# Identity products ahead of the combine, and a first chunk combined by halves: one decoder layer on one Trainium2 core

## The chip, the core and the metric

The kernel runs on one core of one Trainium2 chip. The metric is the device time of one execution in microseconds (us). The core's engines are called by their short names: PE (TensorE, the matrix engine), DVE (VectorE), ACT (ScalarE), POOL (GpSimd) and SP (SyncE, which only starts transfers and waits).

## The reference, cut to what matters

The reference is one layer of a decoder: three token mixers, a normalisation, a mixture of experts, and a second normalisation. There are 512 prompt rows and 32 sample rows of 1024 columns, all in 32-bit floats. The change lies in the last step, in which each row takes the results of its two experts, weighted, and is normalised:

```
u2  = x * (1 + scale_f(c)) + shift_f(c)
moe = sum over the 2 chosen experts of weight * expert(u2)        # 16 experts in all
x   = LayerNorm(ALPHA * x + (1 + gate_f(c)) * moe, ln2_g, ln2_b)
```

## The kernel before, in words

Each engine has its own instruction list, written out by hand; engines meet only at semaphores (`wait_ge`, `then_inc`). The program up to the experts is not touched by the change. What follows is the end of the program.

**Experts.** The 16 experts are worked off one after the other on blocks of 128 gathered rows. For each block PE transposes the rows (L1330), multiplies by the first weights (`gate_up`, L1339), transposes the hidden values (L1348) and multiplies by the second weights (`down`, L1357: two halves of 512 columns, two products each). DVE copies the result out of PSUM (L2491), and SP stores it into a tensor in main memory, `expert_rows` (L484). A branch on `further` follows on every engine, for more blocks of rows when an expert is chosen by more than 128; in the profiled execution there are none.

**Rows back.** When the last three stores have landed, POOL starts ten indirect transfers, `rows_back` (L725). For each of the five chunks of rows (four of 128 rows, one of 32) they gather the results of the two chosen experts into the buffers `BK[c][0]` and `BK[c][1]`; each counts 16 on `back_got[c]`.

**Combine.** ACT has by then made ten diagonal matrices `dg` with the weights (L1719, semaphore `dg_ready`). For chunk c, PE waits for both gathers (`back_got[c]`) and forms weight times rows as a product with the diagonal matrix (L1397): four products, two halves `n` of 512 columns by two experts `k`. A half fills one bank of PSUM; chunk c has the banks 2*(c%3) and the next. `cmb_psum` tells DVE that a chunk is there. From chunk 3 on, PE also waits until DVE has read the banks that it writes again (`cmb_g`).

**Normalise.** DVE's `residual(c)` multiplies by the gate (L2521) and adds the layer's input (L2522, `ln2_sum`). ACT then takes the sum and the sum of squares of each row and a square root (L1723 to L1726, `ln2_sd`). DVE's `result_rows(c)` takes the reciprocal (L2527) and scales and shifts (L2356 and L2357, called from `normed`). SP stores the rows (L520). DVE runs these in a fixed order: residual(0), residual(1), result_rows(0), residual(2), result_rows(1), and so on up to result_rows(4).

The helper `do` makes DVE wait for the semaphore that the instruction counts up, so its operations stand one behind the other.

A product of 512 columns in 32-bit floats is one instruction in the program, and two records in the trace (with two weight loads). An older helper, `busy(n, bank)` (L1258 to L1261), issues n products of the identity matrix `ident` with the first 512 columns of the table of constants `C`; it is called five times during the routing, well ahead of the experts, 22 products in all.

Of the kernel before, what the change touches and what calls it, by code (L numbers as in the profile page):

```python
# [18 lines left out]
ALU = mybir.AluOpType  # L19
# [15 lines left out]
ALPHA = 2 ** 0.25  # L35
# [121 lines left out]
def program(nc, wstream, xT, cT, cst, vec, wgate, segm, wrt, wexp, ssd0, conv0, caug0, m0, pool0, pool_raw, xrows, rowv,  # L157
            y_out_rows, ssd_p, conv_p, cm_p, mm_p, pool_p, ssd_s, conv_s, cm_s, mm_s, pool_s, pool_old,
            u2rows, yrows, rowcopy):
    with ExitStack() as ctx:  # L160
        def sb(name, shape):
            return ctx.enter_context(nc.sbuf_tensor(name, shape, F32))

        def sem(name):
            return ctx.enter_context(nc.semaphore(name))

        C = sb("C", [P, NCST])
# [19 lines left out]
        PS = ctx.enter_context(nc.psum_tensor("PS", [P, 8, 512], F32))  # L187

        def cc(name, rows=P):
            a, w = CST[name]  # L190
            return C[0:rows, a:a + w]
# [5 lines left out]
        ident, one, mean = cc("ident"), cc("one"), cc("mean")  # L197
# [18 lines left out]
        def s0t(g, j):  # L216

            tile, at = (0, j * 512) if g == 0 else (8, j * 512) if j < 4 else (28, (j - 4) * 512)
            return proj[:, tile:min(tile + 8, 32), :].rearrange("p a t -> p (a t)")[:, at:at + 512]
# [67 lines left out]
        BK = [[pf[:, (2 * c + k) * 1024:(2 * c + k + 1) * 1024] for k in range(2)] for c in range(5)]  # L287

        uf, gf, mf = (t[:].rearrange("p a t -> p (a t)") for t in (uT, G, merged))
        res = [uf[:, c * 1024:(c + 1) * 1024] for c in range(4)] + [gf[0:32, 2048:3072]]  # L290
# [6 lines left out]
        rows_p = [work[:, 5120 + i * 1024:6144 + i * 1024] for i in range(3)] + [mf[:, 0:1024]]  # L297
        rows_s = [gsf[0:32, 0:1024], pf[0:32, 15360:16384], pf[0:32, 16384:17408], mf[0:32, 1024:2048]]
# [10 lines left out]
        def banks(b, n):  # L309
            return PS[:, b:b + n, :].rearrange("p b f -> p (b f)")  # L310
# [37 lines left out]
        def out_quarter(name, i, h, m):  # L348
# [8 lines left out]
        dve_step, act_step = sem("dve_step"), sem("act_step")  # L357
# [41 lines left out]
        cmb_psum, cmb_g, dg_ready, first_done, ln2_sum, ln2_sd, y_done = (  # L399
            sem(n) for n in ("cmb_psum", "cmb_g", "dg_ready", "first_done", "ln2_sum", "ln2_sd", "y_done"))  # L400
# [334 lines left out]
        def _(pe):  # L735
            mm = nc.tensor.matmul
# [132 lines left out]
            for kt in range(KT):  # L869
                pe.wait_ge(u_ready, kt + 1)  # L870
                for h in range(2):
                    last = mm(PS[0:68, 4 + h, 0:HALF], wg[:, kt, :], uT[:, kt, h * HALF:(h + 1) * HALF],
                              start=kt == 0, stop=kt == KT - 1)
# [110 lines left out]
            L, cols = NT - TP, slice(TP, NT)  # L984
# [9 lines left out]
            for g in range(2):  # L994
                last = mm(PS[0:L, 6, 256 + g * L:256 + (g + 1) * L], xs[:, 8 + g, :], xsC[:, g, :],
                          start=True, stop=True)
# [3 lines left out]
            for h in range(16):  # L1000
                mm(banks(4, 2)[0:L, h * 64:(h + 1) * 64], Es[0:L, h * L:(h + 1) * L], xdt[0:L, h * 64:(h + 1) * 64],
                   start=True, stop=True)
# [3 lines left out]
            for g in range(2):  # L1006
                for q in range(2):
                    for r in range(4):
                        j = 4 * q + r
                        last = mm(PS[32 * r:32 * r + 32, 6 + g, :], CTm[:, (g * NSEQ + j) * 32:(g * NSEQ + j) * 32 + 32],  # L1010
                                  s0t(g, j), start=q == 0, stop=q == 1, tile_position=(0, 32 * r))
# [3 lines left out]
            for i in range(8):  # L1015
                last = mm(PS[:, 4, i * L:(i + 1) * L], ytok[:, i * P:(i + 1) * P], cc("fold"), start=True, stop=True)
# [25 lines left out]
            for n, (name, i) in enumerate(QKV_BLOCKS):  # L1042
                fast_block(name, i, uT)
                if n == 1:
                    pe.wait_ge(sq_added, KT - 1)
                    for h in range(2):
                        last = mm(PS[:, 5 + h, 0:HALF], mean, SQ[0][:, h * HALF:(h + 1) * HALF], start=True, stop=True)
# [104 lines left out]
            L, cols = NT - TP, slice(TP, NT)  # L1152
# [160 lines left out]
            for n in range(10):  # L1313
                c, k = n // 2, n % 2
                if k == 0:
                    pe.wait_ge(oh_ready, 1)
                last = mm(PS[:, 6, 288:288 + NB], oh[:, c, k, :], ids[:, c, k, :], start=n == 0, stop=n == 9)
# [69 lines left out]
                run_blocks(NE, NB)  # L1387

            pe.wait_ge(dg_ready, 10)
            for c, (t0, L) in enumerate(CHUNKS):  # L1390
                b = 2 * (c % 3)
                pe.wait_ge(back_got[c], 32)
                if c >= 3:
                    pe.wait_ge(cmb_g, c - 2)
                for n in range(2):
                    for k in range(2):
                        last = mm(PS[0:L, b + n, :], dg[0:L, c, k, 0:L], BK[c][k][0:L, n * 512:(n + 1) * 512],  # L1397
                                  start=k == 0, stop=k == 1)
                last.then_inc(cmb_psum, 1)

        @block.scalar
        def _(act):
# [327 lines left out]
        def _(dve):  # L1730
            v = nc.vector
            made = {}

            def do(ins, s=dve_step):

                ins.then_inc(s, 1)
                made[s] = made.get(s, 0) + 1
                dve.wait_ge(s, made[s])
# [55 lines left out]
            def fast_c22(name, i):  # L1794

                _, _, part3 = parts_of(name, i)
                dve.wait_ge(group_done, after(name, i, "p5"))
                do(v.tensor_tensor(out_quarter(name, i, 1, 1), PS[:, 2, 0:HALF], part3, ALU.add), sums_out)  # L1798
# [144 lines left out]
            a, _ = VEC["conv_b"]  # L1943
# [48 lines left out]
            def ssd_weights(s):  # L1992
                _, g = STEPS[s]
                dve.wait_ge(ssd_exp, s + 1)
                e = Es[:, g * 1024:(g + 1) * 1024].rearrange("p (h l) -> p h l", h=8)
                do(v.tensor_tensor(e, e, bc(cbm[:, g * P:(g + 1) * P].unsqueeze(1), [P, 8, P]), ALU.mult), ssd_w)
# [43 lines left out]
            c, L = TP // P, NT - TP  # L2040
# [42 lines left out]
            a, _ = VEC["ssd_D"]  # L2083
# [68 lines left out]
            def ml_weights(s):  # L2152
                _, g = STEPS[s]
                e = Em[:, g * 256:(g + 1) * 256]
                dve.wait_ge(ml_exp, s + 1)
                do(v.tensor_tensor(e, e, scores[g], ALU.mult), ml_w)
# [74 lines left out]
            c, L = TP // P, NT - TP  # L2231
# [48 lines left out]
            for h in range(4):  # L2280
                n, hs = NS + h, hstat[:, 0:32]
# [34 lines left out]
            for i in range(4):  # L2316
# [12 lines left out]
                for m in range(2):  # L2329
                    n = 16 + 2 * i + m  # L2330
# [9 lines left out]
            for rows in (rows_s, rows_p):  # L2340
                n = rows[1].shape[0]
# [21 lines left out]
            for n, c in enumerate(TURN):  # L2363
                L = CHUNKS[c][1]
# [151 lines left out]

            def residual(c):
                L = CHUNKS[c][1]
                r, a = res[c][0:L, :], BK[c][0][0:L, :]
                dve.wait_ge(cmb_psum, c + 1)  # L2520
                do(v.tensor_tensor(a, banks(2 * (c % 3), 2)[0:L, :], (rows_s if c == 4 else rows_p)[3][0:L, :], ALU.mult), cmb_g)  # L2521
                do(v.scalar_tensor_tensor(r, r, ALPHA, a, ALU.mult, ALU.add), ln2_sum)  # L2522

            def result_rows(c):
                L = CHUNKS[c][1]
# [2 lines left out]
                normed(res[c][0:L, :], c, ln2_g, ln2_b, y_done, ALU.add)  # L2528

            residual(0)  # L2530
            for c in range(5):
                if c + 1 < 5:
                    residual(c + 1)
                result_rows(c)
# [153 lines left out]
```

## Time and profile before

| what | us |
|---|---|
| median of 3 runs (lowest, highest) | 1346.94 (1345.51, 1347.34) |
| the profiled execution, its own time | 1347.89 |
| its span in the trace | 1345.7 |
| PE busy in the span | 1256.1 (93%) |
| DVE busy | 637.3 (47%) |
| ACT busy | 247.4 (18%) |
| POOL busy | 347.1 (26%) |

The span is the stretch from the first to the last event of the trace; the execution's own time is 2.19 us longer. Times in rows count from the start of the span. PE is busy nearly all the way, but the shares are an average over stages: from about 1296 us on PE stands still for 13 us and then works through the combine. The granted clock is a share of full speed: 1.00 is 2.4 GHz and 0.50 is 1.2 GHz, the clock's two levels.

### The profile page before, as it was taken

Reading aid. Unit: us, or ns where it says so; the run is one execution under the profiler, and the core shown is the slowest. Engines: PE = TensorE matmul, PEld = TensorE weight load, DVE = VectorE, ACT = ScalarE, POOL = GpSimd, SP = SyncE. Lnnn points to the kernel's source line nnn. Section 1 sums busy time; section 2 is a strip of 40 time slices with the busy share of each in tenths; the row PEclk is TensorE's granted clock in tenths of the full one; section 3 lists DMA queues with packets and bytes.
Section 4 is the critical chain, followed back from the end, with each engine's and each line's share of the span. In section 5 each row is a group of like instructions: output and inputs, shape, how many; then the busy total and the mean of one; then the engine's idle time right before and its main releaser. Section 6 shows DMA issues by size and latency. Waiting matters only on the chain.

```text
span 1345.7 us, 15197 instructions
## 1 busy us (share of the span) xinstructions
PE 1256.1 (93%) x5860; PEld 911.0 (68%) x5860; DVE 637.3 (47%) x1158; ACT 247.4 (18%) x399; POOL 347.1 (26%) x350
## 2 busy tenths in 40 slices
PE   5989999999999999999999999998999989999954
PEld 2667888877877888888887777766668644444421
DVE  0768565555447132236566566563464581111117
ACT  1221221121111010012222222320100111111114
POOL 0434325980002243431111044441200010000020
PEclk9989999999999999999999999999999999999987
DMA  9711332122524212223122355548660546999933
GB/s 389 281 69 65 102 93 86 59 96 66 190 91 157 94 63 94 92 107 85 45 87 50 136 172 188 189 150 319 249 255 33 207 172 222 342 340 356 326 127 124
DMA packets 46615, 214.26 MB, mean 159 GB/s; under 512 B 5457, under 2 KB 19121, under 8 KB 32329
## 3 DMA queue, kind: packets, MB, share of 16 engines
q1 hardware_dynamic: 32720, 158.18, 32.8%
q0 software_dynamic: 13824, 55.13, 11.6%
q8 instruction: 46, 0.75, 0.2%
q14 instruction: 25, 0.20, 0.0%
HBM read 181.60 MB, written 32.05 MB: 159 GB/s over the span
## 4 chain that ended last, share of the span: by engine, by line
PE 76%; DVE 11%; DMA 9%; ACT 2%; issue 1%; POOL 0%; SPq 0%; DVEq 0%; ACTq 0%; POOLq 0%
PE PS L819 30%; PE PS L759 17%; PE PS L1339 5%; PE PS L1240 4%; DMA proj<-in_wexp 3%; PE PS L1357 3%; DMA ring<-in_wstream 2%; DMA ring<-in_wexp 2%; DMA G<-in_rowv 1%; PE PS L1184 1%; PE PS L923 1%; PE PS L954 1%; PE PS L837 1%; DVE proj L1907 1%; PE PS L1114 1%
## 5 line engine op out<-in xcount | busy, mean ns | idle before, releaser
L819 PE MATMUL PS<-uT,ring 128*128 128x272 f32 x736 | 185.7, 397 | 2.9 <-ACT merged L1426 2.9
L819 PEld LDWEIGHTS PS<-uT,ring 128*128 128x128 f32 x736 | 139.4, 191 | 34.2 <-issue 6.2
L759 PE MATMUL PS<-proj,ring 128*128 128x272 f32 x512 | 121.5, 393 | 1.6 <-ACT proj L1529 1.6
L759 PE MATMUL PS<-uT,ring 128*128 128x272 f32 x512 | 120.7, 393 | 0.0
L759 PEld LDWEIGHTS PS<-uT,ring 128*128 128x128 f32 x512 | 96.4, 190 | 23.9 <-issue 5.2
L759 PEld LDWEIGHTS PS<-proj,ring 128*128 128x128 f32 x512 | 96.3, 190 | 22.9 <-ACT proj L1529 2.1
L551 POOL TENSOR_TENSOR shared<-ring 128x512 f32<-128x512 f32 x16 | 20.4, 1275 | 225.2 <-PE PS L819 175.8
L819 PE MATMUL PS<-proj,ring 128*128 128x272 f32 x288 | 73.6, 401 | 3.2 <-DVE proj L1798 1.6
L1339 PE MATMUL PS<-proj,work 128*128 128x512 f32 x160 | 71.9, 603 | 4.2 <-DMA proj<-in_wexp 4.2
L551 POOL TENSOR_TENSOR work<-ring 128x512 f32<-128x512 f32 x22 | 29.5, 1341 | 168.5 <-PE PS L819 168.4
L819 PEld LDWEIGHTS PS<-proj,ring 128*128 128x128 f32 x288 | 55.1, 193 | 17.3 <-issue 6.0
L551 POOL TENSOR_TENSOR work<-work,ring 128x512 f32<-128x512 f32 x44 | 60.7, 1380 | 1.9 <-POOL ring L551 0.2
L2478 DVE TENSOR_TENSOR work<-work,PS 128x256 f32<-128x256 f32 x16 | 6.7, 422 | 112.5 <-ACT work L1701 111.4
L1240 PE MATMUL PS<-ring,merged 128*128 128x256 f32 x256 | 57.3, 381 | 0.0
L1339 PEld LDWEIGHTS PS<-proj,work 128*128 128x128 f32 x160 | 30.1, 194 | 39.5 <-issue 36.0
L707 POOL DMA_INDIRECT work<-u_rows,ridx x16 | 15.8, 989 | 150.6 <-PE PS L1330 125.1
L1240 PEld LDWEIGHTS PS<-ring,merged 128*128 128x128 f32 x256 | 47.9, 190 | 7.5 <-issue 1.3
L551 POOL TENSOR_TENSOR ring<-ring 128x512 f32<-128x512 f32 x38 | 51.6, 1357 | 0.0
L819 PE MATMUL PS<-G,shared 128*128 128x272 f32 x192 | 50.2, 401 | 0.0
L819 PE MATMUL PS<-work 128*128 128x272 f32 x192 | 47.9, 392 | 0.0
L551 POOL TENSOR_TENSOR shared<-shared,ring 128x512 f32<-128x512 f32 x32 | 44.1, 1378 | 1.3
L819 PE MATMUL PS<-uT,work 128*128 128x272 f32 x176 | 43.9, 392 | 0.0
(512 smaller groups left out, 2037.3 us busy)
## 6 DMA issues: line engine op xcount, KB each, us to landing
ring<-in_wstream SPq DMA_DIRECT2D x79, 1024.0 KB, 5.0
proj<-in_wexp SPq DMA_DIRECT2D x10, 3072.0 KB, 13.3
ring<-in_wexp SPq DMA_DIRECT2D x6, 3072.0 KB, 12.7
expert_rows<-proj SPq DMA_DIRECT2D x16, 512.0 KB, 13.2
proj<-in_caug POOLq DMA_DIRECT2D x10, 514.0 KB, 6.0
out_cm_s<-proj POOLq DMA_DIRECT2D x10, 514.0 KB, 6.9
proj<-in_wstream SPq DMA_DIRECT2D x4, 1024.0 KB, 9.6
expert_rows<-proj POOLq DMA_DIRECT2D x1, 4096.0 KB, 14.3
```

The lines of the kernel that those rows point to most:

```text
L551: g_.tensor_tensor(dst, x, y, ALU.add).then_inc(weight_sums, 1)
L707: pool.indirect_dma_start(X3[b % NBUF], None, u2rows, bass.IndirectOffsetOnAxis(ap=ridx[:, b:b + 1], axis=0)).then_inc(x_got[b % NBUF], 16)
L759: last = mm(acc(mi)[:, h, :], wblk(b % RING, kt, mi), rhs[:, kt, h * HALF:(h + 1) * HALF], start=kt == 0, stop=kt == KT - 1)
L819: last = mm(PS[:, bank, 0:HALF], w[:, q, :], t[:, q, :], start=new and q == 0, stop=q == 3, skip_group_check=True)
L837: last = mm(PS[32 * j:32 * j + 32, ada_bank(n), 0:256], cTs[:, kt, :], (ahead(b) if b < RING else ring[:, b % RING, :])[:, kt * 256:(kt + ...
L923: last = mm(PS[:, 4, (h - 8 * g) * 64:(h - 8 * g + 1) * 64], Es[:, h * P:(h + 1) * P], xdt[:, h * 64:(h + 1) * 64], start=True, stop=True)
L954: last = mm(acc(n % 2)[:, h, :], ring[:, b0 % RING, (g * 2 + k) * 256 + m * P:(g * 2 + k) * 256 + m * P + P], upt[:, 2 * g + k, h * HALF:( ...
L1114: last = mm(PS[:, 4 + j, 0:257], qs[:, (2 * h + k) * P:(2 * h + k + 1) * P], CT[:, h, k, :], start=False, stop=k == 1)
L1184: mm(PS[:, 5 + m % 3, 0:257], km[32 * r:32 * r + 32, jh, k * P:(k + 1) * P], vs[32 * r:32 * r + 32, :], start=True, stop=True, tile_positi ...
L1240: last = mm(PS[:, 2 * (c % 2) + i // 2, i % 2 * 256:i % 2 * 256 + 256], merged[:, kt, t0:t0 + P], ring[:, b % RING, kt * 256:(kt + 1) * 25 ...
L1339: last = mm(PS[:, 2, :], XT3[b % NBUF][:, kt, :], E3[b % NBUF][:, kt * 512:(kt + 1) * 512], start=kt == 0, stop=kt == KT - 1)
L1357: last = mm(PS[:, 4 + n, :], HT3[b % NBUF][:, f * P:(f + 1) * P], E3[b % NBUF][:, 4096 + f * 1024 + n * 512:4096 + f * 1024 + (n + 1) * 51 ...
```

## The change

Before the loop over the chunks, PE issues 24 products of the identity with the constants into bank 7 of PSUM, which nobody reads. `cmb_psum` is counted up after each half instead of after each chunk. For chunk 0 DVE does its two operations by halves of 512 columns, the first half when one half is there; the other chunks wait for both halves and work as before.

```
             pe.wait_ge(dg_ready, 10)
+            for _ in range(24):
+                mm(PS[:, 7, :], ident, C[:, 0:512], start=True, stop=True)
             for c, (t0, L) in enumerate(CHUNKS):
                 b = 2 * (c % 3)
                 pe.wait_ge(back_got[c], 32)
...
                         last = mm(PS[0:L, b + n, :], dg[0:L, c, k, 0:L], BK[c][k][0:L, n * 512:(n + 1) * 512],
                                   start=k == 0, stop=k == 1)
-                last.then_inc(cmb_psum, 1)
+                    last.then_inc(cmb_psum, 1)
...
             def residual(c):
                 L = CHUNKS[c][1]
-                r, a = res[c][0:L, :], BK[c][0][0:L, :]
-                dve.wait_ge(cmb_psum, c + 1)
-                do(v.tensor_tensor(a, banks(2 * (c % 3), 2)[0:L, :], (rows_s if c == 4 else rows_p)[3][0:L, :], ALU.mult), cmb_g)
-                do(v.scalar_tensor_tensor(r, r, ALPHA, a, ALU.mult, ALU.add), ln2_sum)
+                r, a, gate = res[c][0:L, :], BK[c][0][0:L, :], (rows_s if c == 4 else rows_p)[3][0:L, :]
+                if c:
+                    dve.wait_ge(cmb_psum, 2 * c + 2)
+                    do(v.tensor_tensor(a, banks(2 * (c % 3), 2)[0:L, :], gate, ALU.mult), cmb_g)
+                    do(v.scalar_tensor_tensor(r, r, ALPHA, a, ALU.mult, ALU.add), ln2_sum)
+                else:
+                    for n in range(2):
+                        h = slice(512 * n, 512 * n + 512)
+                        dve.wait_ge(cmb_psum, n + 1)
+                        do(v.tensor_tensor(a[:, h], PS[0:L, n, :], gate[:, h], ALU.mult), cmb_g if n else dve_step)
+                        do(v.scalar_tensor_tensor(r[:, h], r[:, h], ALPHA, a[:, h], ALU.mult, ALU.add), ln2_sum if n else dve_step)
```

On PE the end of the instruction list reads so before the change, from the last expert's `hidden_T` on (one row per kind, with the count of products):

```order
L1348 MATMUL PS<-C,work 128x128 x2
L1357 MATMUL PS<-proj,work 128x512 x4
L1386 UNCONDITIONAL_BRANCH
L1397 MATMUL PS<-proj,G 128x512 x16
L1397 MATMUL PS<-proj,G 32x512 x4
```

And so after it (L1399 is the former L1397; the branch rows belong to the blocks that are not run here):

```order
L1348 MATMUL PS<-C,work 128x128 x2
L1357 MATMUL PS<-proj,work 128x512 x4
L1386 UNCONDITIONAL_BRANCH
L1391 MATMUL PS<-C 128x512 x24
L1399 MATMUL PS<-proj,G 128x512 x16
L1399 MATMUL PS<-proj,G 32x512 x4
```

Between the last expert's products and the first product on gathered rows there are now 24 products of 512 columns; nothing else on PE has moved.

On DVE the first operations after the experts are these before the change (residual(0), residual(1), then the reciprocal of result_rows(0)):

```order
L2521 TENSOR_TENSOR proj<-PS,merged 128x1024
L2522 SCALAR_TENSOR_TENSOR uT<-uT,proj 128x1024
L2521 TENSOR_TENSOR proj<-PS,merged 128x1024
L2522 SCALAR_TENSOR_TENSOR uT<-uT,proj 128x1024
L2527 RECIPROCAL xs<-xs 128x1
```

And these after it:

```order
L2530 TENSOR_TENSOR proj<-PS,merged 128x512
L2531 SCALAR_TENSOR_TENSOR uT<-uT,proj 128x512
L2530 TENSOR_TENSOR proj<-PS,merged 128x512
L2531 SCALAR_TENSOR_TENSOR uT<-uT,proj 128x512
L2524 TENSOR_TENSOR proj<-PS,merged 128x1024
L2525 SCALAR_TENSOR_TENSOR uT<-uT,proj 128x1024
L2536 RECIPROCAL xs<-xs 128x1
```

Two operations of 1024 columns have become four of 512; the order of the chunks is the same.

## Rows read from the trace of the kernel before

**Rows 1.** The chain that ended last, 1290 to 1346: start us, us, what.
```profile
1291.95 3.71 PE PS L1357 x8
...
1295.69 1.24 DVE proj L2491
...
1296.94 4.13 DMA expert_rows<-proj
...
1301.15 1.15 issue
1302.30 0.94 POOL proj L725
...
1303.54 5.24 DMA proj<-expert_rows,ridx
...
1308.91 5.50 PE PS L1397 x8
...
1314.43 1.24 DVE proj L2521
...
1315.69 1.24 DVE uT L2522
...
1317.02 1.16 ACT proj L1723 x2
...
1320.99 0.30 ACT xs L1726
...
1342.06 1.27 DVE G L2357
```

**Rows 2.** Slices of 1 us: PE, PEld, DVE, ACT, POOL busy, PEclk (granted clock), DMA.
```profile
1297.00:1298.00 1.00, 0.00 (x0) 0.00 (x0) 0.00 (x0) 0.00 (x0) 0.00 (x0) 1.00 0.33 111
1298.00:1299.00 1.00, 0.00 (x0) 0.00 (x0) 0.00 (x0) 0.00 (x0) 0.00 (x0) 0.96 0.98 393
1299.00:1300.00 1.00, 0.00 (x0) 0.00 (x0) 0.00 (x0) 0.00 (x0) 0.00 (x0) 0.50 0.10 33
...
1312.00:1313.00 1.00, 1.00 (x3) 0.30 (x2) 0.00 (x0) 0.00 (x0) 0.74 (x1) 0.72 0.95 381
1313.00:1314.00 1.00, 1.00 (x4) 0.52 (x3) 0.00 (x0) 0.00 (x0) 0.69 (x2) 1.00 1.04 422
```

**Rows 3.** PE in order of time, end of the experts and combine: start us, us, records.
```profile
1291.95 3.70 PE L1357 MATMUL PS<-ring,work 128*128 128x512 f32 x8 [1.43 <-DVE work L2483]
1308.91 19.33 PE L1397 MATMUL PS<-proj,G 128*128 128x512 f32 x40 [13.26 <-DMA proj<-expert_rows,ridx]
```

**Rows 4.** DVE in order of time, 1313 to 1346, with the idle time before each.
```profile
1317.94 1.23 DVE L2521 TENSOR_TENSOR proj<-PS,merged 128x1024 f32<-128x1024 f32 x1 [1.02 <-PE PS L1397]
1319.20 1.23 DVE L2522 SCALAR_TENSOR_TENSOR uT<-uT,proj 128x1024 f32<-128x1024 f32 x1
1321.38 0.16 DVE L2527 RECIPROCAL xs<-xs 128x1 f32<-128x1 f32 x1 [0.96 <-ACT xs L1726]
...
1340.57 0.15 DVE L2527 RECIPROCAL xs<-xs 32x1 f32<-32x1 f32 x1 [0.34 <-ACT xs L1726]
```

**Rows 5.** The older identity products: line L1261, and PE's timeline, 1072 to 1097.
```profile
L1261 PE MATMUL PS<-C x44: 592/592/697, 1064.4 to 1095.4; 128*128 128x512 f32 x44
...
1073.11 5.42 PE L1261 MATMUL PS<-C 128*128 128x512 f32 x12
...
1082.08 6.28 PE L1261 MATMUL PS<-C 128*128 128x512 f32 x14
```

**Rows 6.** DVE groups by form, nearest to a half chunk: busy us, mean ns.
```profile
L1979 DVE TENSOR_TENSOR work<-PS,tg 128x512 f32<-128x512 f32 x8 | 5.5, 691 | 1.1 <-ACT proj L1458 0.8
L1907 DVE SCALAR_TENSOR_TENSOR proj<-merged,V,proj 128x511 f32<-128x511 f32 x6 | 5.4, 899 | 0.2
```

**Rows 7.** The gathers' line L725: the ten transfers, and issue to landing.
```profile
L725 POOL DMA_INDIRECT proj<-expert_rows,ridx x10: 860/941/941, 1302.3 to 1313.4; - x10
...
DMA to landing us min/median/max: 4.4/5.9/7.4
```

## Prediction

> **What bounds the kernel now.** I read the chain of waits first, because it tells which stretch sets the end. Behind the last expert it runs through one long detour [rows 1]: PE ends the last `down` at 1295.66, DVE copies the result out, the store lands at about 1301.07, POOL gets past its branch and starts the gathers at 1302.30, and the second gather lands at 1308.78. Only then does PE begin the first chunk, at 1308.91, and needs 5.50 us for its eight records. DVE starts on it at 1314.43. In this detour PE waits 13.26 us [rows 3]; nothing on PE is wanted in that time.
>
> Next the windows by slices, for the clock. The granted clock is still 1.00 (2.4 GHz) from 1297 to 1298, 0.96 in the slice after, and 0.50 (1.2 GHz) from 1299 on; PE had had no work since 1295.66. It comes back during the first chunk, 0.72 in the slice from 1312 and 1.00 in the next [rows 2]. So the first chunk is slow: at full clock eight records of 512 columns take 3.70 us including the tail of the last [rows 3], against 5.50 here.
>
> Then DVE's timeline, for what happens with a gain or a loss at that point. DVE has 1.02 us idle before residual(1), waiting for PE, and 0.96 before the first reciprocal, waiting for ACT [rows 4]. From 1321.38 on it stands only once more, 0.34 us before the last chunk's reciprocal, until its last operation, which starts at 1342.06 [rows 1, 4]. That last wait hangs on DVE's own residual(4) through ACT. From 1321.38 to the end everything therefore moves as one piece, and the question is when the first reciprocal starts. It needs two things: ACT's chain on chunk 0, and DVE's own residual(1), which stands ahead of it in DVE's order.
>
> **The 24 identity products.** How long do they last? The trace has the same product, 22 times: 44 records on the line of `busy`, so each product is two records, of median 592 ns, overlapping [rows 5]. Their spacing comes out of two batches: 12 records take 5.42 us and 14 take 6.28, so two more records cost 0.86 us, 0.43 each. The `down` products agree: 3.70 us for eight. A product is thus 0.86 us at full clock. 24 of them are 48 records: 5.42 + 36 x 0.43 = 20.90 us, of which 0.16 (592 less 430 ns) is the tail of the last record, beside which the next one already starts: 20.74 us until PE is free.
>
> When do they start? `dg_ready` has been full since ACT's diagonal matrices, made while the last experts ran, and the products need nothing from the gathers. So they follow directly on `down`, whose last record frees PE at 1295.66 - 0.16 = 1295.50. The clock there is 1.00 and they keep PE at work, so I take the full clock for all of them. They end at 1295.50 + 20.74 = 1316.24. The gathered rows of chunk 0 are there at 1308.78. **PE comes to them 7.33 us later than now** (1316.24 less 1308.91). Only about 15 products (13.4 / 0.86) fit into the wait.
>
> The start has a bound on the far side. POOL, behind its own branch on `further`, shows 1.15 us of "issue" before its first gather [rows 1]. If PE paid the same at its branch, the products would end 1.15 us later; I take nothing, because PE's wait is inside `down` and the branch can be passed while those eight records run. On the near side nothing can start sooner than 1295.50.
>
> **The combine afterwards.** PE arrives with the clock up, so chunk 0 no longer has its slow records. Four records (the first half) are complete at 1316.24 + 4 x 0.43 + 0.16 = 1318.12, the second half at 1319.84, chunk 1 at 1323.28. No gather is late for these: the last one is issued at 1313.4 and the longest of the ten took 7.4 us, so even chunk 4 is there by 1320.8 [rows 7], well before PE has gone through four chunks. PE's waits for read banks are no limit either: chunk 3 is due at 1326.7 and needs DVE's multiplication of chunk 0, done at 1320.6 (below).
>
> **The halves on DVE.** The trace has no half of this operation. The nearest rows are a multiplication of 512 columns out of PSUM, 0.69 us, and a scalar-tensor-tensor of 511 columns, 0.90 us [rows 6]; the full scalar-tensor-tensor takes the same 1.23 us as the full multiplication [rows 4], so I take 0.69 for both and keep 0.90 as the other end. First half: 1318.14, both operations done at 1319.58, under cover of PE's second half. Second half: starts 1319.86, done at 1321.27 (1321.48 with 0.90). Undivided, chunk 0 would be done at 1319.86 + 2 x 1.24 = 1322.34, so the halves give about 1.1 us on this path.
>
> **The first reciprocal.** ACT now runs from 1317.02 to 1321.29 for chunk 0, 4.27 us, and starts 0.09 after DVE's addition, with 0.09 more until DVE's reciprocal [rows 1, 4]. That gives 1321.27 + 4.45 = 1325.72. DVE's residual(1) waits for PE until 1323.28 and takes 2 x 1.24 + 0.04, ending at 1325.80; the reciprocal follows at 1325.82. The two arms tie within 0.1 us, and the later one, PE's, decides. So of the 1.1 us of the halves nearly all is used, and a still faster half would give nothing. Against 1321.38 the reciprocal is **4.44 us later**, and so is the end: PE's later chunks are ready before DVE asks for them (chunk 2 at 1326.7, wanted at 1328.7), and ACT's next chain starts when residual(1) ends, with over 2 us to spare.
>
> **The sum.** Products +7.33 at PE's start; the clock gives back 1.90 on chunk 0 (5.50 against 3.60, the eight records up to their last result); the halves give back 1.0 of what is left on the way to the reciprocal. 7.33 - 1.90 - 1.0 = 4.4. On the profiled execution that is 1347.89 + 4.4 = 1352.3, and its span 1350.1. The profiled execution lies 0.95 above the median of the runs shown, so I put the timed result at 1346.94 + 4.4 = **1351.3 us, 0.33% slower**. A measurement of this kernel can tell about 0.2% (2.7 us) from no change.
>
> One rule of the Trainium skill would have the products much shorter. The row gives 0.86 us for one at full clock [rows 5]. The page "TensorE: Matmul & The Clock Gate", section "Back-to-back issue gap", gives the gap between isolated products at full clock as N/2.4 + 2.5 ns, an estimate of 0.216 us for 512 columns, which is a quarter of the row. By it the 24 would be over after 5.2 us. The trace does not agree for this kernel's 32-bit floats, and the page "FP8 and Floating Point Precision", section "TensorE Precision Notes", says why: true FP32 is four passes through the array, an estimate of 4 x 0.216 = 0.86 us.
>
> **Rivals.**
>
> *The products end in time (faster).* If a product cost one record, 0.43 us, 24 would take 10.4 us and end at 1305.9, 3.0 us before the rows are there. The clock was still at 1.00 some 2.3 us after the last work [rows 2], so it could still be up at 1308.91 or fall just before. Then the halves of chunk 0 are there at 1310.8 and 1312.5, chunk 1 at 1316.0; the reciprocal follows ACT or residual(1) at about 1318.5, 2.9 us sooner: 1344.0. It decides below (1308.91 - 1295.50) / 24 = 0.56 us a product. Against it stand 44 records for 22 products. I give it 4%.
>
> *The products are far too short, and only the halves act (no change).* With a product at 0.22 us PE would be idle from about 1300.7, the clock would be at 0.50 again at 1308.9 as it is now, and chunk 0 as slow as now. The halves alone make chunk 0 done at 1314.43 + 1.41 = 1315.84 instead of 1316.93, but residual(1) still ends at 1320.43, so the reciprocal gains 0.9: 1346.0. The same rows speak against it. 4%.
>
> *The late arrival is partly forgiven (no change).* If the gathers of the timed runs landed some us later than in the profiled one, the products would cost less. A landing 2 us later would leave under 2.7 us of loss. The ten landings vary between 4.4 and 7.4 us [rows 7], but the runs are within 1.83 us of each other and the profiled one is above them, not below. 5%.
>
> *The products start late (slower still).* With POOL's 1.15 us of issue at PE's branch the end moves to +5.6, so 1352.5. 10%.
>
> **How the numbers follow.** The forecast has 77%, the late start 10%; together 87% for slower by over 0.2%. No change has 4 + 5 = 9%, faster 4%. The forecast's own range: 4.2 (records at 0.425) to 4.8 (0.44 apart, halves at 0.90), plus and minus 1 us for where a median of such runs may lie, 1350.1 to 1352.8. The range takes in the late start above, with its 1 us, and a part of the forgiven arrival below: 1349.3 to 1353.6.
>
> **What would show it.** The trace after should have 48 records on the new line, 0.43 apart, from 1295.5 to 1316.2, with the clock at 1.00 throughout; PE's idle time of 13.26 us gone, and no wait on the gathers in front of the combine; eight records of chunk 0 in 3.6 us; four DVE operations of about 0.7 us; the first reciprocal near 1325.8, reached with no wait on ACT worth naming; from there to the end the same 24 us. In the chain of waits the stores and gathers should be gone, and the new products in their place. I am wrong if the products end before 1309, if PE starts them only after some idle time, or if DVE's later chunks take in the delay.

## The result, and the profile after

The changed kernel is slower: 1354.26 us (median of 20 runs, 1348.88 to 1358.40) against 1348.78 for the kernel before (20 runs, 1344.74 to 1353.41; the first three of them are those of the table above). The ratio is 1.0040, with a 95% interval from 1.0026 to 1.0054: 5.4 us, 3.5 to 7.3. The forecast was +4.4 us, on a base of 1346.94.

The profiled execution took 1354.93 us, with a span of 1353.1. These are the lines of its chain of waits that answer to [rows 1]:

```profile
1293.52 3.70 PE PS L1357 x8
1297.22 1.08 issue
1298.30 20.87 PE PS L1391 x48
1319.17 6.88 PE PS L1399 x16
```

The stores, POOL's branch and the gathers have gone from the chain; the products stand in their place (L1391). The line that the forecast did not have is the second: 1.08 us of "issue" between `down` and the first product, in which the profile names nothing that PE waits for. The products' own line and the gathers' line, of the same kernel:

```profile
L1391 PE MATMUL PS<-C x48: 592/592/697, 1298.3 to 1318.6; 128*128 128x512 f32 x48
...
L725 POOL DMA_INDIRECT proj<-expert_rows,ridx x10: 860/938/939, 1303.6 to 1314.8; - x10
```

There are 48 records, two for a product. POOL issues the first gather at 1303.64, about as long after the end of `down` as before (6.42 us against 6.64): the products delay neither the stores nor the issue of the gathers. From issue to landing the ten take 4.3 to 8.0 us, median 6.3, against 4.4 to 7.4, median 5.9, before; the longest takes 8.0 without the products too (the run with the halves only). The clock is up when the combine begins, here in a slice of 1 us with PE's busy share first and the granted clock third from the end:

```profile
1319.00:1320.00 1.00, 1.00 (x4) 0.52 (x3) 0.00 (x0) 0.00 (x0) 0.00 (x0) 1.00 0.20 41
```

DVE's timeline for the same stretch, with the idle time before each operation:

```profile
1320.92 0.69 DVE L2530 TENSOR_TENSOR proj<-PS,merged 128x512 f32<-128x512 f32 x1 [22.44 <-PE PS L1399]
1321.65 0.69 DVE L2531 SCALAR_TENSOR_TENSOR uT<-uT,proj 128x512 f32<-128x512 f32 x1
1322.71 0.69 DVE L2530 TENSOR_TENSOR proj<-PS,merged 128x512 f32<-128x512 f32 x1 [0.37 <-PE PS L1399]
1323.43 0.69 DVE L2531 SCALAR_TENSOR_TENSOR uT<-uT,proj 128x512 f32<-128x512 f32 x1
1326.14 1.22 DVE L2524 TENSOR_TENSOR proj<-PS,merged 128x1024 f32<-128x1024 f32 x1 [2.02 <-PE PS L1399]
1327.40 1.23 DVE L2525 SCALAR_TENSOR_TENSOR uT<-uT,proj 128x1024 f32<-128x1024 f32 x1
1328.66 0.17 DVE L2536 RECIPROCAL xs<-xs 128x1 f32<-128x1 f32 x1
```

Each half takes 0.69 us, the scalar-tensor-tensor too. The reciprocal follows residual(1) directly; before, it waited 0.96 us for ACT [rows 4].

Executions differ by several us before this stretch begins: `down` ended at 1295.66 in the trace before, at 1297.22 in this one and at 1289.63 in the earliest of the ten traces of this document. Therefore the traces are compared from the end of `down` (the "end stretch" below runs from there to the first reciprocal). Before, it was 1321.38 - 1295.66 = 25.72 us. Now it is 1328.66 - 1297.22 = 31.44, **5.72 us more**, and from the reciprocal to the end of the span it is 24.3 before and 24.4 now. The timed difference of 5.4 us, with its 3.5 to 7.3, agrees with the end stretch alone.

### The profile page after: what moved, and what is told of

The parts are those of the page before. It is cut to its first block, busy times and chain, and to the rows that moved or that the text cites. A ratio compares the mean times of both kernels' runs of the same rounds, so it can differ in the third digit from the quotient of the medians.

```text
span 1353.1 us, 15295 instructions
## 1 busy us (share of the span) xinstructions
PE 1274.7 (94%) x5908; PEld 919.4 (68%) x5908; DVE 637.4 (47%) x1160; ACT 247.3 (18%) x399; POOL 347.7 (26%) x350
## 4 chain that ended last, share of the span: by engine, by line
PE 76%; DVE 11%; DMA 9%; ACT 1%; issue 1%; POOL 1%; SPq 0%; DVEq 0%; ACTq 0%; POOLq 0%
PE PS L819 30%; PE PS L759 17%; PE PS L1339 5%; PE PS L1240 4%; DMA proj<-in_wexp 4%; DMA ring<-in_wstream 3%; PE PS L1357 3%; PE PS L1391 2%; DMA G<-in_rowv 1%; PE PS L1184 1%; PE PS L923 1%; DMA ring<-in_wexp 1%; PE PS L954 1%; DVE proj L1909 1%; PE PS L837 1%
## 5 line engine op out<-in xcount | busy, mean ns | idle before, releaser
L551 POOL TENSOR_TENSOR shared<-ring 128x512 f32<-128x512 f32 x16 | 21.0, 1311 | 226.3 <-PE PS L819 175.8
L1339 PE MATMUL PS<-ring,work 128*128 128x512 f32 x96 | 42.5, 596 | 1.6 <-DMA ring<-in_wexp 1.6
```

The source lines that it names most:

```text
L551: g_.tensor_tensor(dst, x, y, ALU.add).then_inc(weight_sums, 1)
L1339: last = mm(PS[:, 2, :], XT3[b % NBUF][:, kt, :], E3[b % NBUF][:, kt * 512:(kt + 1) * 512], start=kt == 0, stop=kt == KT - 1)
```

## The experiments

One table for all, from the profiled executions. "First record" is the start of the combine's first record on PE, counted from the end of `down`; "to the reciprocal" runs from that record to the first reciprocal; the end stretch is the sum of the two.

| kernel | first record, us | to the reciprocal, us | end stretch, us |
|---|---|---|---|
| before | 13.25 | 12.47 | 25.72 |
| changed | 21.79 | 9.65 | 31.44 |
| halves only | 12.81 | 11.18 | 23.99 |
| 24 products only | 21.80 | 10.57 | 32.37 |
| 24 ahead of the branch | 20.44 | 9.65 | 30.09 |
| wait after the products | 21.81 | 9.65 | 31.46 |
| 48 products | 42.44 | 9.65 | 52.09 |
| 12 products | 12.64 | 9.76 | 22.40 |
| 6 products | 12.83 | 12.09 | 24.92 |
| 12 products, undivided | 12.60 | 10.69 | 23.29 |

Timed results below are medians of 6 to 12 runs against 17 or 28 of the kernel before on the same chip. Three kernels (the wait after the products, 48 products, 6 products) were run once; for them the trace is the evidence.

The theory under test: the products keep PE past the arrival of the gathered rows, and the 1.08 us ahead of them are PE's own branch; the halves are a small gain. The rivals stand with each run.

### The halves without the products

```
-            for _ in range(24):
-                mm(PS[:, 7, :], ident, C[:, 0:512], start=True, stop=True)
```

> The products are left out, the halves of chunk 0 stay. From the end of the last down product to the first reciprocal the kernel before needs 25.72 us and the changed one 31.44. Theory (the products alone make the loss, by keeping PE past the arrival of the gathered rows; the halves are harmless): PE waits for the gathers again, the first eight records of the combine run in part at half clock as before, 5.4 to 5.6 us, and the stretch is 24.8 us, 0.9 shorter than before, since residual(1) then holds the reciprocal; time equal to the kernel before within its noise, at most 0.9 us faster. Rival (counting a semaphore by halves or the extra DVE operations cost something of their own): 26 us or more.

The time is 1346.19 us against 1345.50 for the kernel before on the same chip, ratio 1.0003 (0.9988 to 1.0018): no difference that the runs can tell. Nothing of the loss is left. PE waits for the gathers again:

```profile
1292.09 3.70 PE L1357 MATMUL PS<-ring,work 128*128 128x512 f32 x8 [1.43 <-DVE work L2483]
1308.61 18.96 PE L1397 MATMUL PS<-proj,G 128*128 128x512 f32 x40 [12.83 <-DMA proj<-expert_rows,ridx]
```

The end stretch is 1.73 us shorter than before, where 0.9 was expected. Of this, 0.44 is gathers that happened to land sooner. The rest above 0.9 is the clock, which came up sooner after the start: residual(1) starts 8.66 us after the combine's first record here (1317.27 less 1308.61), and 9.03 us before [rows 3, 4].

### The products without the halves

```
-                if c:
+                if c >= 0:
                     dve.wait_ge(cmb_psum, 2 * c + 2)
```

> The 24 products stay, chunk 0 is combined undivided again (DVE waits for both halves). Theory (the halves shorten ACT's arm by 1.0 us, and in the changed kernel this is used nearly in full): the stretch from the end of down to the first reciprocal is 32.4 us against 31.44, because the reciprocal then waits about 1 us for ACT. Rival (residual(1) holds the reciprocal anyway, the halves give nothing): 31.4 us with no wait on ACT.

The end stretch is 32.37 us, and the reciprocal waits 0.96 us for ACT, as expected:

```profile
1325.68 0.16 DVE L2536 RECIPROCAL xs<-xs 128x1 f32<-128x1 f32 x1 [0.96 <-ACT xs L1728]
```

The time is 1352.24 us against 1345.50, ratio 1.0057 (1.0038 to 1.0075). The products alone make the loss, and by the traces the halves take 0.9 us off it; the timed runs could not tell so little.

ACT's chain on chunk 0, for which the reciprocal waits here, holds a piece that the later chunks do not have. In the trace of the kernel before it is

```profile
1319.69 1.28 ACT L1726 ACT_TABLE_LOAD   x1
```

ACT takes 4.27 us for chunk 0 with it, and 3.00 for chunk 1 without it (1321.31 to 1324.31), and it is idle for 25.68 us ahead of chunk 0. An estimate from these rows: with the load moved into that idle time, the wait of 0.96 us would go without any halves. No run tried it.

### The products ahead of the branch

```
             run_blocks(0, NE)
+            for _ in range(24):
+                mm(PS[:, 7, :], ident, C[:, 0:512], start=True, stop=True)
             with pe.If(further > 0):
                 run_blocks(NE, NB)
 
             pe.wait_ge(dg_ready, 10)
-            for _ in range(24):
-                mm(PS[:, 7, :], ident, C[:, 0:512], start=True, stop=True)
```

> All 24 products stay, but stand ahead of PE's branch on further (and so ahead of the wait for the diagonal matrices) instead of behind both. Theory (the 1.08 us of issue time between down and the products is PE's branch, paid in the open): the products follow directly on down, idle time there under 0.1 us, the branch is hidden under the products, and the stretch from the end of down to the first reciprocal is 30.2 to 30.4 us against 31.44. Rival (the delay belongs to the first identity product itself, its weights or its place in the instruction list): the 1.08 us stay and the stretch is 31.4.

```profile
1286.70 3.70 PE L1357 MATMUL PS<-ring,work 128*128 128x512 f32 x8 [1.43 <-DVE work L2485]
1290.24 20.76 PE L1387 MATMUL PS<-C 128*128 128x512 f32 x48
1310.84 17.44 PE L1399 MATMUL PS<-proj,G 128*128 128x512 f32 x40
```

The first product starts 3.54 us after the first record of `down`, beside the tail of its last; no idle time is left. The end stretch is 30.09 us, a little below what was expected. That is the forecast's own sum for the changed kernel: 25.72 + 4.44 = 30.16. So the products' place behind the branch costs 1.35 us of the 5.72 us of end stretch; the other 4.37 are their length, less what the clock and the halves give back. The time is 1349.51 us against 1345.50, ratio 1.0032 (1.0020 to 1.0043); the timed runs alone do not tell this kernel from the changed one (1.0040, 1.0026 to 1.0054).

### The wait behind the products

```
-            pe.wait_ge(dg_ready, 10)
             for _ in range(24):
                 mm(PS[:, 7, :], ident, C[:, 0:512], start=True, stop=True)
+            pe.wait_ge(dg_ready, 10)
```

> 24 products behind the branch as in the changed kernel, but the wait for the ten diagonal matrices comes after the products instead of ahead of them. Theory (the 1.08 us between down and the products is PE's branch): the idle time stays at 1.1 us and the stretch from the end of down to the first reciprocal at 31.4 us. Rival (the wait on the semaphore costs it): no idle time, stretch 30.1 us, as with the products ahead of the branch.

```profile
1289.77 3.70 PE L1357 MATMUL PS<-ring,work 128*128 128x512 f32 x8 [1.43 <-DVE work L2485]
1294.58 20.87 PE L1390 MATMUL PS<-C 128*128 128x512 f32 x48 [1.10 <-issue]
```

The idle time stays, 1.10 us, and the end stretch is 31.46; the one execution took 1351.38 us. The wait costs nothing; the branch, which alone is left between `down` and the products here, does.

The branch has a record of its own, which is not counted as busy time (PEldq). Here it is in three traces, with its length in ns and its start: the kernel before, the changed kernel, and the products ahead of the branch.

```profile
L1386 PEldq COMPARE_BRANCH  x1: 4711/4711/4711, 1292.0 to 1292.0; - x1
...
L1386 PEldq COMPARE_BRANCH  x1: 4711/4711/4711, 1293.5 to 1293.5; - x1
...
L1388 PEldq COMPARE_BRANCH  x1: 444/444/444, 1303.1 to 1303.1; - x1
```

In the changed kernel it starts beside the first record of `down` (1293.52) and ends near 1298.2, just ahead of the first product (1298.30). So the branch does run beside the 3.70 us of `down`; at 4.71 us it is longer, and the idle time is what is left over. With the products ahead of it, it takes 0.44 us and ends while products are still running. Why the same branch takes 4.71 us in one place and 0.44 in the other, no run here shows.

### Twice as many products

```
-            for _ in range(24):
+            for _ in range(48):
```

> 48 products instead of 24. Theory (each product beyond the gathers' arrival is 0.863 us on the way to the end, one for one): 20.7 us more, the stretch from the end of down to the first reciprocal is 52.1 us, time about 1375. Rival (DVE, ACT or later waits take in a part): under 51 us.

The end stretch is 52.09 us, 20.65 more for 24 more products: 0.860 each, one for one. The one execution took 1375.09 us. Nothing later takes in any of it.

### Twelve products

```
-            for _ in range(24):
+            for _ in range(12):
```

> 12 products instead of 24. They last 10.4 us; with 1.1 us of delay ahead of them they end 11.5 us after down, the gathers land at about 13.2. Theory (the loss is only the overshoot of the products; the clock is kept up by them): PE is idle for about 1.7 us, the granted clock is still 1.00 when the rows come, the first eight records take 3.6 us and the stretch from the end of down to the first reciprocal is 22.8 us, 2.9 shorter than before; time 0.2% faster. Rival (the products do not help the clock over an idle gap, so nothing is to be had from them): first eight records 5.4 us again, stretch 24.8 us, time as before.

```profile
1290.18 3.70 PE L1357 MATMUL PS<-ring,work 128*128 128x512 f32 x8 [1.43 <-DVE work L2485]
1294.97 10.57 PE L1391 MATMUL PS<-C 128*128 128x512 f32 x24 [1.09 <-issue]
1306.52 17.55 PE L1399 MATMUL PS<-proj,G 128*128 128x512 f32 x40 [0.99 <-DMA proj<-expert_rows,ridx]
```

PE waits 0.99 us for the gathers; the granted clock is 1.00 in every slice across this gap. These are the two slices that the gap falls in:

```profile
1305.00:1306.00 1.00, 0.54 (x2) 0.00 (x0) 0.00 (x0) 0.00 (x0) 0.91 (x1) 1.00 1.05 324
1306.00:1307.00 1.00, 0.48 (x1) 0.30 (x2) 0.00 (x0) 0.00 (x0) 0.69 (x2) 1.00 0.80 295
```

The end stretch is 22.40 us, 3.32 less than before, of which 0.61 is gathers that landed sooner. The time is 1343.07 us against 1345.50, ratio 0.9977 (0.9959 to 0.9994): faster than the kernel before, if by little, where the same edit with the full count is slower. The rival, that a gap spoils the effect, falls for a gap of this size.

### Six products

```
-            for _ in range(24):
+            for _ in range(6):
```

> 6 products. They end about 6.3 us after down, and PE is then idle for some 6.5 us until the gathers land. Theory (the gain of twelve comes from the clock still being up when the rows are there): the granted clock is 0.50 by then, the first eight records take 5.2 to 5.5 us, and from the first record of the combine to the first reciprocal it is 11.2 us, as without products. Rival (any products that shorten the idle time help): 9.8 us, as with twelve.

PE is idle for 6.33 us behind the products. The slices of 1 us, with PE busy first and the granted clock third from the end:

```profile
1300.00:1301.00 1.00, 0.06 (x1) 0.00 (x0) 0.00 (x0) 0.00 (x0) 0.71 (x1) 1.00 0.00 0
...
1304.00:1305.00 1.00, 0.00 (x0) 0.00 (x0) 0.00 (x0) 0.00 (x0) 0.69 (x2) 0.63 1.02 352
1305.00:1306.00 1.00, 0.00 (x0) 0.00 (x0) 0.00 (x0) 0.00 (x0) 0.69 (x2) 0.50 0.80 238
...
1311.00:1312.00 1.00, 1.00 (x4) 0.52 (x3) 0.62 (x1) 0.00 (x0) 0.73 (x1) 0.95 1.04 426
```

The clock is down again when the rows come (1306.38) and comes back near 1311. The rival falls: six products save nothing. From the first record to the reciprocal it is 12.09 us, 0.9 more than the 11.2 expected, because the clock came back later in the chunk than in the run with the halves only: chunk 0 took 6.1 us, against 5.2 there and the 5.2 to 5.5 that were expected. The one execution took 1344.88 us, inside what the kernel before shows on that chip (1342.46 to 1353.99).

### Twelve products, chunk 0 undivided

```
-            for _ in range(24):
+            for _ in range(12):
...
-                if c:
+                if c >= 0:
                     dve.wait_ge(cmb_psum, 2 * c + 2)
```

> 12 products, chunk 0 undivided. With twelve products and halves it was 9.76 us from the first record of the combine to the first reciprocal. Theory (the halves shorten ACT's arm by about 1 us whenever the clock is up): 10.7 us, with about 0.9 us of waiting for ACT ahead of the reciprocal; time 0.07% more than with halves, which the runs can hardly tell, so 0.1 to 0.2% faster than the kernel before. Rival (the halves are worth nothing): 9.8 us.

It is 10.69 us from the first record to the reciprocal, with 0.96 us of waiting for ACT. With a fast chunk 0 the halves are worth 0.93 us, as with 24 products. The time is 1346.01 us against 1347.77, ratio 0.9984 (0.9964 to 1.0004), not clear of one.

## Why the prediction was off

**The direction and its mechanism held.** The products take 20.71 us from the first record to the first of the combine (1298.30 to 1319.01); the forecast had 20.74. They outlast the gathers, and each costs its full 0.86 us beyond that, which the run with 48 shows. The clock is at 1.00 at the combine, and the halves give 0.9 us (forecast 1.0). From the first record to the reciprocal the forecast had 9.58 us (1316.24 to 1325.82); it is 9.65.

**The term that was mis-sized is the start of the products.** The prediction put them directly on `down`, at 0.16 us before its last record ends, and wrote of POOL's 1.15 us that "I take nothing, because PE's wait is inside `down` and the branch can be passed while those eight records run." The branch is begun beside those records, as assumed, but it outlasts them: 4.71 us against 3.70. The products start 1.08 us after `down`, 1.24 later than put. The two places of the products, ahead of the branch and behind it, show that the branch is the cause; moving the wait shows that the wait is not. With the term, 4.44 + 1.24 = 5.68, against 5.72 in the traces.

The missing number stood in the trace of the kernel before, where the 13 us of waiting cover it: the branch starts at 1292.0 and lasts 4.71 us, so PE is past it at 1296.7 and not at the 1295.50 of the prediction. It was the rival "the products start late", at +5.6, that came true, with 10%; and idle time ahead of the products was a sign of being wrong that the prediction had named. The rival's size is luck as far as the runs show: its 1.15 us were POOL's, whose own branch record lasts 0.05 us and ends before that stretch begins.

**The base moved as well.** The forecast of 1351.3 stood on 1346.94, the median of three runs; over 20 runs the kernel before has 1348.78. The measured 1354.26 is 2.96 above the forecast: 1.84 of it is the base; the rest (1.1) is about the size of the branch's term, though the timed difference, 3.5 to 7.3 us, holds the forecast 4.4 as well as 5.7, and only the traces tell them apart. The range ended at 1353.6 and left out the measured time for both reasons together: 1348.78 + 4.44 = 1353.2 and 1346.94 + 5.72 = 1352.7 both lie inside it. The plus and minus 1 us for where a median lies was too small: single executions of the kernel before range over 8.7 us in 20 runs, while the three that were shown range over 1.83.

**The rivals that went the other way** failed where the prediction put their condition, at the length of one product: 48 records, 0.43 us apart. The forgiven arrival fails too: it would have left under 2.7 us of loss, and the timed loss is 3.5 to 7.3. In the five traces in which PE waits for the gathered rows, they let it start 12.60 to 13.25 us after `down`, never the 2 us later that the rival needed.

## What to carry to other kernels

Work that is put into an engine's wait to keep its clock up must fit into the wait: count its records times their spacing from the trace, and add what lies ahead of it, before choosing a number. Here, with the halves, 12 products that ended 1 us before the rows gained 3.3 us of end stretch (0.6 of it from gathers that landed sooner); 24 lost 5.7, and 6 left so much idle time behind them that the clock had fallen again. No count between 12 and 24 was run.

A branch in an engine's list is hidden only by as much queued work as it lasts. Look up its own record before putting its cost at nothing: here 4.71 us stood against 3.70 us of work. With the 24 products ahead of the branch instead of behind it, 1.35 us of the loss went.

## What the runs showed of the hardware that was not expected

PE's branch over the unused blocks has a record of 4.71 to 4.76 us in all nine kernels that have it directly behind `down`. Seven of them have the products behind it, and there it leaves 1.08 to 1.13 us of idle time, although eight records, 3.70 us of work, run beside it. With 24 products ahead of it the record lasts 0.44 us. In the trace of the changed kernel the other four engines' records of their branches on `further` last 0.05 to 0.06 us.

The clock's return was not the same in the three traces in which PE began the combine at half clock. It began at 1308.91 in the trace before, at 1308.61 in the one with the halves only, and at 1306.38 in the one with six products. The slices in which the granted clock rose were those from 1312 (0.72), 1311 (0.74) and 1311 (0.95), and chunk 0 took 5.5, 5.2 and 6.1 us. Each is one execution of another kernel, after 13.26, 12.83 and 6.33 us of idle time, so whether the execution or the idle time makes the difference is not shown. A gain or loss of half a microsecond in this chunk, between two single traces, should not be put down to an edit.
